# Spatial matrices, taps and norm gains turned by VectorE in squares of 32 instead of by TensorE

### What does this kernel compute?

```python
def chunked_gmlp(h, w_in, v_g, w_s, b_s, w_out):
    uv = jax.nn.gelu(h @ w_in)
    u, v = jnp.split(uv, 2, axis=-1)
    v = rms_norm(v.reshape(B, S, G_A, GD_A), v_g.reshape(G_A, GD_A))
    v = v.reshape(B, S // CHUNK, CHUNK, G_A, GD_A)
    w = w_s * causal[None]
    mixed = jnp.einsum('gts,bnsgd->bntgd', w, v) + b_s.T[None, None, :, :, None]
    return (u * mixed.reshape(B, S, D_A)) @ w_out

def conv_ffn(h, w_up, conv_w, conv_b, w_down):
    a = h @ w_up
    ap = jnp.pad(a, ((0, 0), (CONV_W - 1, 0), (0, 0)))
    c = conv_b + sum(ap[:, tap:tap + S] * conv_w[tap] for tap in range(CONV_W))
    gate, val = jnp.split(c, 2, axis=-1)
    return (jax.nn.silu(gate) * val) @ w_down

# in each layer
mix = chunked_gmlp(rms_norm(h, pre_mix_g[layer]), ...)   # or the attention
h = h + rms_norm(mix, post_mix_g[layer])
f = conv_ffn(rms_norm(h, pre_ffn_g[layer]), ...)
h = h + rms_norm(f, post_ffn_g[layer])
```

### What does the change do?

The turns by TensorE of the spatial matrices, the taps and the later gains are dropped, and with them the copies out of PSUM. VectorE transposes 32x32 squares within SBUF instead; the loads put each square where its transpose belongs, in pieces of 32 floats (128 bytes), in four loads for each matrix set, tap or gain vector (one for each 32 partitions). GpSimd issues 44 such loads after its first inverse root; all but the first wait for two memsets that VectorE does inside the third block of `gate_v`. VectorE waits for the spatial loads, and later for taps and gains, between units of the fourth block. The mask is applied after the transpose, to `ws_t`. The first gain vector (`mix_rows`) is still turned by TensorE. The tile of ones is dropped for one that existed.

```diff
+    SQ = 32
+    QUADS = P // SQ
+    CONV_ROWS = 2 * FT // TB
+    gain_rows = place("gain_rows", [P, 3, SQ], F32, arena + 40 * KB)
+    mix_rows = place("mix_rows", [2 * KT, P], F32, arena + 45 * KB)
+    conv_rows = place("conv_rows", [P, 2, TAPS + 1, TB, SQ], F32, arena + 41 * KB)
...
+    gains = sb("gains", [P, 3, SQ])
+    conv_cols = sb("conv_cols", [P, 2, TAPS + 1, TB, SQ])
...
-            pool.wait_ge(unit_used, RING)
-            pool.dma_start(ws_nat[:, :, :], a_w_spatial[0].rearrange("g t s -> t g s")).then_inc(spatial_loaded, 16)
-            for layer in range(2):
-                row = layer * (TAPS + 1)
-                pool.dma_start(conv_rows[0:2 * FT, row:row + TAPS, :], ffn_conv_w[layer].rearrange("t (f p) -> f t p", p=P)
-                               ).then_inc(taps_loaded, 16)
-                pool.dma_start(conv_rows[0:2 * FT, row + TAPS, :], ffn_conv_b[layer].rearrange("(f p) -> f p", p=P)
-                               ).then_inc(taps_loaded, 16)
-            pool.dma_start(gain_rows[2 * KT:4 * KT, :], pre_ffn_g.rearrange("l (k p) -> (l k) p", p=P)
-                           ).then_inc(gains_loaded, 16)
-            pool.dma_start(gain_rows[4 * KT:5 * KT, :], kv_norm_g.rearrange("(k p) -> k p", p=P)).then_inc(gains_loaded, 16)
+            pre_rsqrt(0)
             pool.dma_start(v_gain[:, :], a_v_norm_g[0:1, :].to_broadcast([P, D])).then_inc(v_gain_loaded, 16)
-            pre_rsqrt(0)
-            pool.wait_ge(spatial_loaded, 16)
-
-            pool.affine_select(out=ws_nat[:, :, :], in_=ws_nat[:, :, :], compare_op=ALU.is_ge, fill=0.0,
-                               base=0, pattern=[[0, G], [-1, P]], channel_multiplier=1).then_inc(spatial_masked, 1)
+            spatial_rows = a_w_spatial[0].rearrange("g t s -> (g t) s").rearrange("(n r) s -> r n s", r=SQ)
+            def load_spatial(q):
+
+                pool.dma_start(ws_nat[q * SQ:(q + 1) * SQ, :, :].rearrange("r g (n s) -> r (g n) s", s=SQ),
+                               spatial_rows[:, :, q * SQ:(q + 1) * SQ]).then_inc(spatial_loaded, 16)
+
+            def load_taps(layer, taps):
+                for tap in taps:
+                    from_row = ffn_conv_w[layer, tap] if tap < TAPS else ffn_conv_b[layer]
+                    tap_rows = from_row.rearrange("(r b p) -> r b p", b=TB, p=P)
+                    for q in range(QUADS):
+                        pool.dma_start(conv_rows[q * SQ:q * SQ + CONV_ROWS, layer, tap, :, :],
+                                       tap_rows[:, :, q * SQ:(q + 1) * SQ]).then_inc(taps_loaded, 16)
+
+            ffn_squares = pre_ffn_g.rearrange("l (k p) -> (l k) p", p=P)
+            kv_squares = kv_norm_g.rearrange("(k p) -> k p", p=P)
+            load_spatial(0)
+            pool.wait_ge(taps_cleared, 1)
+            for q in range(QUADS):
+                pool.dma_start(gain_rows[q * SQ:(q + 1) * SQ, 1, :], ffn_squares[:, q * SQ:(q + 1) * SQ]
+                               ).then_inc(gains_loaded, 16)
+                pool.dma_start(gain_rows[q * SQ:q * SQ + KT, 2, :], kv_squares[:, q * SQ:(q + 1) * SQ]
+                               ).then_inc(gains_loaded, 16)
+            load_spatial(1)
+            load_taps(0, range(0, 2))
+            load_spatial(2)
+            load_taps(0, range(2, TAPS + 1))
+            load_spatial(3)
+            load_taps(1, range(0, TAPS + 1))
+
+            pool.wait_ge(spatial_turned, 1)
+            pool.affine_select(out=ws_t[:, :, :], in_=ws_t[:, :, :], compare_op=ALU.is_ge, fill=0.0,
+                               base=0, pattern=[[0, G], [1, P]], channel_multiplier=-1).then_inc(ws_ready, 1)
...
-                if b == 2:
-                    act.wait_ge(spatial_turned, 1)
-                    act.copy(ws_t[:, :, :].rearrange("p (b g) s -> p b (g s)", b=4), ps[:, 4:8, :]
-                             ).then_inc(ws_ready, 1)
...
-            units(gate_v.unit(2), 0, U)
-            units(gate_v.unit(3), 0, RING)
-            dve.wait_ge(taps_turned, 1)
-            dve.tensor_copy(gains[:, 2 * KT:NGAIN], ps[:, 6, 2 * KT:NGAIN])
-            dve.tensor_copy(conv_cols[:, :, :, :].rearrange("p l t f -> p l (t f)"),
-                            ps[:, 4:6, 0:(TAPS + 1) * 2 * FT]).then_inc(taps_ready, 1)
-            units(gate_v.unit(3), RING, U)
+            units(gate_v.unit(2), 0, 1)
+
+            dve.memset(gain_rows[:, 2, :], 0.0)
+            dve.memset(conv_rows[:, :, :, :, :], 0.0).then_inc(taps_cleared, 1)
+            units(gate_v.unit(2), 1, U)
+            units(gate_v.unit(3), 0, 2)
+            dve.wait_ge(spatial_loaded, 16 * QUADS)
+            dve.transpose(ws_t[:, 0:G // 2, :].rearrange("p g t -> p (g t)"),
+                          ws_nat[:, 0:G // 2, :].rearrange("p g t -> p (g t)"))
+            units(gate_v.unit(3), 2, RING)
+            dve.transpose(ws_t[:, G // 2:G, :].rearrange("p g t -> p (g t)"),
+                          ws_nat[:, G // 2:G, :].rearrange("p g t -> p (g t)")).then_inc(spatial_turned, 1)
+            units(gate_v.unit(3), RING, RING + 2)
+            dve.wait_ge(taps_loaded, 16 * 2 * (TAPS + 1) * QUADS)
+            dve.wait_ge(gains_loaded, 16 * 2 * QUADS)
+            dve.transpose(gains[:, 1:3, :].rearrange("p c k -> p (c k)"),
+                          gain_rows[:, 1:3, :].rearrange("p c k -> p (c k)"))
+            dve.transpose(conv_cols[:, :, :, :, :].rearrange("p l t b r -> p (l t b r)"),
+                          conv_rows[:, :, :, :, :].rearrange("p l t b r -> p (l t b r)")).then_inc(taps_ready, 1)
+            units(gate_v.unit(3), RING + 2, U)
...
                 for m in range(TB):
-                    tile = i * TB + (part * FT + m)
-                    w = conv_cols[:, layer, tap, bass.ds(tile, 1)]
+                    row = bass.ds(i + part * FT // TB, 1)
+                    w = conv_cols[:, layer, tap, m, row]
...
             tokens_out(gate_v, 0, x_parts, x_ready, lambda u: UK * u + UK, t=0)
-            pe.wait_ge(spatial_masked, 1)
+            tokens_out(gate_v, 1, x_parts, x_ready, lambda u: UK * u + UK)
             pe.wait_ge(row_ready, 1)
-            for g in range(G):
-                tr = pe.transpose(ps[:, 4 + g // 4, (g % 4) * P:(g % 4 + 1) * P], ws_nat[:, g, :], ident[:, :])
-            tr.then_inc(spatial_turned, 1)
-            for hb in range(2):
-                tokens_out_block(gate_v, 1, hb, x_parts, x_ready, lambda u: UK * u + UK)
-                if hb == 0:
-
-                    pe.wait_ge(ws_ready, 1)
-                    pe.wait_ge(taps_loaded, 16 * 4)
-                    for row in range(2 * (TAPS + 1)):
-                        c = (row % (TAPS + 1)) * 2 * FT
-                        pe.transpose(ps[:, 4 + row // (TAPS + 1), c:c + 2 * FT], conv_rows[0:2 * FT, row, :],
-                                     ident[0:2 * FT, 0:2 * FT])
-                    pe.wait_ge(gains_loaded, 16 * 2)
-                    tr = pe.transpose(ps[:, 6, 0:NGAIN], gain_rows[0:NGAIN, :], ident[0:NGAIN, 0:NGAIN])
-                    tr.then_inc(taps_turned, 1)
-            pe.wait_ge(taps_ready, 1)
             with pe.Fori(0, gate_u.pairs) as i:
                 columns_out(gate_u, i, x_parts, x_ready, 0, flip=1)
...
             pe.wait_ge(v_normed, 3 * (U - RING))
+            pe.wait_ge(ws_ready, 1)
```

More of the change, by code:

```diff
@@ L146, in build_trunk @@
     ws_nat = place("ws_nat", [P, G, P], F32, arena + 32 * KB)
-    gain_rows = place("gain_rows", [P, P], F32, arena + 40 * KB)
-    conv_rows = place("conv_rows", [P, 2 * (TAPS + 1), P], F32, arena + 41 * KB)
+    SQ = 32
[4 more added lines that the diff above has]
+    conv_rows = place("conv_rows", [P, 2, TAPS + 1, TB, SQ], F32, arena + 41 * KB)
     g_parts = place("g_parts", [P, FT, 2, T], F32R, arena)
@@ L176, in build_trunk @@
     later = sb("later", [P, P], F32R)
-    ones = sb("ones", [P, P])
     row_scale = sb("row_scale", [P, T])
     mask = sb("mask", [P, P])
-    NGAIN = 5 * KT
-    gains = sb("gains", [P, NGAIN])
-    conv_cols = sb("conv_cols", [P, 2, TAPS + 1, 2 * FT])
+    assert 2 * KT == SQ and 2 * FT == TB * CONV_ROWS and FT % TB == 0
+    gains = sb("gains", [P, 3, SQ])
+    conv_cols = sb("conv_cols", [P, 2, TAPS + 1, TB, SQ])
     half_neg = sb("half_neg", [P, KT * NH])
@@ L195, in build_trunk @@
     PRE_GAIN = (0, 2 * KT, KT, 3 * KT)
-    KV_GAIN = 4 * KT
     KV_NORM = 2
@@ L221, in build_trunk @@
         ones_ready = sem("ones_ready")
-        spatial_masked = sem("spatial_masked")
+        taps_cleared = sem("taps_cleared")
         gains_turned = sem("gains_turned")
-        taps_turned = sem("taps_turned")
         spatial_turned = sem("spatial_turned")
@@ L419, in _ @@
             pool.memset(ident[:, :], 0.0).then_inc(constants, 1)
-            pool.memset(ones[:, :], 1.0).then_inc(constants, 1)
             pool.memset(mask[:, :], 1.0).then_inc(constants, 1)
-            pool.wait_ge(constants, 4)
+            pool.wait_ge(constants, 3)
+            pool.wait_ge(ones_ready, 1)
```

(31 more changed lines are left out.)

### Where does the old version spend its time?

One profiled execution on the slowest core, in us unless ns is written; L12 is line 12 of the kernel. 1 busy time (PEld: TensorE's weight loads), 2 busy tenths in 40 slices (PEclk: granted clock), 3 DMA queues, 4 the chain that ended last, 5 costly groups with the idle time before them and its releaser, 6 DMA issues.

```text
span 2150.4 us, 32197 instructions
## 1 busy us (share of the span) xinstructions
PE 2136.2 (99%) x11314; PEld 1831.5 (85%) x11314; DVE 1438.2 (67%) x1765; ACT 1015.2 (47%) x1168; POOL 33.5 (2%) x55
## 2 busy tenths in 40 slices
PE   9999999999999999999999999999999999999998
PEld 7888888888888888888888888888888888888887
DVE  6477478787777874444765674577877778774444
ACT  5444464444444444443644574464444444444342
POOL 1010000000000000000000000000000000000000
PEclk9999999999999999999999999999999999999999
DMA  8665556665666666556566544656666666666664
GB/s 282 186 186 176 177 179 197 191 186 177 203 188 192 186 199 206 193 186 194 177 189 191 174 153 154 206 169 194 186 178 201 190 190 186 180 222 194 194 192 151
DMA packets 209342, 406.26 MB, mean 189 GB/s; under 512 B 12593, under 2 KB 14737, under 8 KB 208625
## 3 DMA queue, kind: packets, MB, share of 16 engines
q1 hardware_dynamic: 207904, 398.51, 60.1%
q0 software_dynamic: 1312, 6.69, 0.9%
q10 hardware_dynamic: 48, 0.02, 0.0%
HBM read 403.06 MB, written 2.10 MB: 188 GB/s over the span
## 4 chain that ended last, share of the span: by engine, by line
PE 97%; DMA 1%; DVE 1%; issue 0%; ACT 0%; SPq 0%; POOL 0%; DVEq 0%; POOLq 0%; ACTq 0%
PE ps L1373 37%; PE ps L1376 18%; PE ps L1387 12%; PE ps L1389 12%; PE ps L1388 12%; PE ps L1340 1%; DMA raw<-in_a_w_in 1%; PE ps L1343 1%; PE ps L1303 0%; DVE w_lo L838 0%; PE ps L1306 0%; PE ps L1471 0%; PE ps L1561 0%; PE ps L1628 0%; PE ps L1599 0%
## 5 line engine op out<-in xcount | busy, mean ns | idle before, releaser
L838 DVE TENSOR_TENSOR w_lo<-raw,w_hi 128x1024 fp32r<-128x1024 f32 x750 | 915.0, 1226 | 652.3 <-ACT w_hi L499 647.1
L499 ACT CAST w_hi<-raw 128x1024 fp32r<-128x1024 f32 x750 | 782.3, 1049 | 946.4 <-PE ps L1376 528.8
L1373 PE MATMUL ps<-x_parts,w_hi 128*128 128x512 f32 x3136 | 1089.3, 394 | 0.0
L1376 PE MATMUL ps<-x_parts,w_lo 128*128 128x256 f32 x3136 | 869.7, 277 | 0.0
L1373 PEld LDWEIGHTS ps<-x_parts,w_hi 128*128 128x128 f32 x3136 | 588.1, 188 | 137.2
L1376 PEld LDWEIGHTS ps<-x_parts,w_lo 128*128 128x128 f32 x3136 | 589.1, 188 | 0.0
L1387 PE MATMUL ps<-w_hi,g_parts 128*128 128x512 f32 x704 | 274.0, 389 | 0.0
L1389 PE MATMUL ps<-w_hi,g_parts 128*128 128x512 f32 x704 | 273.9, 389 | 0.0
L1388 PE MATMUL ps<-w_lo,g_parts 128*128 128x512 f32 x704 | 273.9, 389 | 0.0
L1387 PEld LDWEIGHTS ps<-w_hi,g_parts 128*128 128x128 f32 x704 | 132.2, 188 | 27.6
L1389 PEld LDWEIGHTS ps<-w_hi,g_parts 128*128 128x128 f32 x704 | 132.2, 188 | 27.3
(11 more groups left out here) (170 smaller groups left out, 1715.4 us busy)
## 6 DMA issues: line engine op xcount, KB each, us to landing
raw<-in_ffn_w_up SPq DMA_DIRECT2D x352, 512.0 KB, 3.7
raw<-in_ffn_w_down SPq DMA_DIRECT2D x176, 512.0 KB, 4.5
raw<-in_a_w_in SPq DMA_DIRECT2D x62, 512.0 KB, 4.2
raw<-in_a_w_out SPq DMA_DIRECT2D x32, 512.0 KB, 4.5
raw<-in_b_w_q SPq DMA_DIRECT2D x32, 512.0 KB, 4.6
raw<-in_w_k SPq DMA_DIRECT2D x32, 512.0 KB, 4.6
raw<-in_w_v SPq DMA_DIRECT2D x32, 512.0 KB, 4.6
raw<-in_b_w_o SPq DMA_DIRECT2D x32, 512.0 KB, 4.4
```

The costliest lines, as they stand in the source:

```text
L499: act.copy(w_hi[:, slot, :, :], raw[:, slot, :, :]).then_inc(unit_hi, 1)
L838: dve.tensor_tensor(w_lo[:, slot, :, :], raw[:, slot, :, :], w_hi[:, slot, :, :].bitcast(F32), ALU.subtract).then_inc(unit_split, 1)
L1373: pe.matmul(ps[:, bank + m, :], w_hi[:, slot, kk, m * P:(m + 1) * P], src[:, kt, :, :].rearrange("p a t -> p (a t)"), start=first, stop=False,
L1376: mm = pe.matmul(ps[:, bank + m, 0:T], w_lo[:, slot, kk, m * P:(m + 1) * P], src[:, kt, HI, :], start=False, stop=last, skip_group_check=True)
```

### How long did it take before?

| | us |
|---|---|
| time, median of 3 (2151.77 to 2151.87) | 2151.83 |
| the profiled execution, its own time | 2152.46 |
| its span in the trace | 2150.4 |
| TensorE products busy in the span | 2136.2 (99%) |
| VectorE busy | 1438.2 (67%) |
| ScalarE busy | 1015.2 (47%) |
| GpSimd busy | 33.5 (2%) |
| DMA share from 20 to 30 and from 30 to 40 us | 0.83, 0.99 |
| GpSimd's time for one issue of the loads concerned | 0.49 to 1.35 |

### What was expected?

TensorE's first projection, its products back to back, was taken to bound the kernel where the change acts. Removing 1.67 + 0.63 + 0.16 + 1.15 = 3.6 us gave about 2148.2; predicted 2148.3 us, range 2147.0 to 2157.0.

### What happened to the run time?

The changed kernel takes 2147.47 us (median of 19 runs, 2146.48 to 2148.66) against 2151.56 us for the kernel before (19 runs, 2149.58 to 2153.28).

The account below looks back on a forecast made before the run.

Parts of the forecast that it names:

- The turns: On TensorE, sixteen spatial turns push the next product 1.67 us, nine of taps and gains 0.63, products behind 0.16 longer; removed.
- The stall of 1.15 us: GpSimd's masking at 40.43 us slows a split to 2.98 from 1.23 us, TensorE waits 1.15; all counted as gain.
- That the loads leave the crowded stretch: Loads leave the stretch from 20 to 40 us, where the DMA share is 0.83 to 0.99; second reason for the 1.15.
- The masking at its new time costs nothing: GpSimd's masking moves to a time when VectorE's splits are ahead; no cost was entered for it.
- VectorE's added work: Two memsets and four transposes, 1.2 us for each large one, some 5 us in all, held by VectorE's idle gaps.
- When the last spatial load lands: GpSimd's loads run from about 53 to 79 us; the last spatial one, issued near 70, takes 9.8 us, lands near 80.
- The edge: TensorE waits only if the last spatial load lands past about 82 us, since splits run about three units ahead.
- the way to the slow side: Small pieces slow or holding up weights: VectorE waits some 10 us beyond its lead, about 2160 us; slower given 0.24.

### Why was the prediction right, and where it was off?

The forecast was 2148.3 us for a kernel of 2151.83 us, from a sum of 3.6 us; measured were 2147.47 against 2151.56 us, ratio 0.9983 (0.9977 to 0.9989), 3.7 us. The main cause of the gain is that TensorE, busy 99% of the span, no longer makes the 25 turns, 2.46 us; a stall of 1.15 us that has gone with the masking and the early loads is the rest (1.43 us with the slower products behind it), less 0.2 us that a late split costs the new kernel.

**The turns, forecast 2.46 us from how far they pushed the products behind them: right.** With the turns alone put back into the changed kernel the time was 2149.81 us, 2.4 us above the changed kernel by the ratios (0.9994 and 0.9983). With nearly all of them done four times in the old kernel it was 2158.39 us, 6.9 us more, where the trace shows 7.06 us more between the turns and what follows. The price is the distance to the next product (1.67 us for sixteen, about 0.10 us each) and not their busy time (1.91 us) or the mean of one (272 ns), since they overlap.

**The stall of 1.15 us, forecast to go whole: right, and worth 1.43.** The products just behind the wait also start somewhat further apart, so that the two traces part by 1.43 us there. The stall isn't an accident of one trace: with the turns done four times and all else as in the old kernel it was 1.25 us. In the old kernel a split by VectorE took 2.98 us instead of 1.23 because GpSimd's masking of 2.0 us lay over it, and it began late because its weights had taken 11.0 us to land. With the masking alone moved the stall was gone (2150.11 us against 2151.24); with the loads other than the spatial one moved behind the masking it was gone too (2150.01 us). Each difference is about 1 us and its interval reaches 1.000, so for this part it is the trace, where the wait is there or isn't, that shows it. The forecast named the masking first and the DMA stretch as a second reason; the traces say that a wait of this size needed both, so removing either gives the same 1.15, and removing both gives it once.

**That the loads leave the crowded stretch: half right.** They left the stretch from 20 to 40 us and crowded the one from 37 to 49. There `v_gain` and the first spatial load made three units of weights land 10.9 to 11.2 us after their issue, as late as the unit behind the old stall. The masking no longer fell on it, and the split of the first of them ended at 51.55 us, 0.98 us before TensorE took the unit up. The forecast has no such near miss. Two more traces with the changed kernel's loads show it too, with 0.9 us to spare where the turns are back and 0.6 where the last spatial load is issued last; no run moved `v_gain` alone, so this is read from the waits.

**The masking at its new time costs nothing: right.** It again meets a split: two splits take 4.13 us together instead of 2.3 (84.72 us), one of them 3.0, and the masking takes 2.90 instead of 2.00. No product of TensorE waits for them.

**VectorE's added work, forecast as some 5 us in idle gaps: right.** Memsets of 0.09 and 0.91 us and transposes of 1.25, 1.24, 0.23 and 1.20 us make 4.9 us. A transpose of 128x1024 takes what a split of that size takes. Only the one behind the last spatial load touched TensorE, by 0.2 us.

**When the last spatial load lands, forecast near 80 us: met at about 80.1, but by errors that offset each other.** Issues were forecast from 53 to 79 us and ran from 55.7 to 81.3. They began 2.7 us late, because the memsets ahead of them stood behind a split whose weights came late in the newly crowded stretch. From there to the last spatial issue (70.99 us) it took 15.3 us instead of 17, and from issue to landing 9.1 instead of 9.8. So a quarter of the matrices in pieces of 128 bytes took nearly the 9.8 us of the whole in rows of 512. It isn't a fixed figure, as the four quarters took 7.4 to 11.1 us, and the one that was issued alone after all the tap loads 4.0. The forecast's times lie on the axis of the old trace less what it expected to gain; on that axis everything here is 1.4 us later (1.1 for the earlier opening and 0.3 for the slower products), so against TensorE the load landed at 81.5 and not at 80. VectorE asked for it at 74.1 us, 75.5 on the forecast's axis, where near 77 was forecast: without the sixteen turns its splits come 1.67 us earlier too.

**The edge, forecast at about 82 us and so 2 us behind the landing: this step was off.** The forecast doesn't say what it takes off for VectorE's work between the landing and the end of the split, which is the transpose and the split itself, 1.25 + 1.2 us. In the old trace TensorE takes that unit up here:

```profile
87.53 0.39 PE L1387 MATMUL ps<-w_hi,x_parts 128*128 128x512 f32 x1
```

Less the 3.6 us of the forecast's gain and less these 2.45 us, the edge is at 81.5 on its axis. So of its 2 us of room 0.5 were missing from the edge and 1.5 went with the later landing, and none was left. In the times of the changed trace, TensorE would have taken the unit up at 82.45 us (82.22 + 0.23), the edge is near 80.0, and the split ended near 82.5: the weight load waited 0.37 us and the products lost 0.2 us.

With that one load issued 8.4 us later (it landed 3.4 us later) TensorE waited 3.35 us, ran at half clock for 5.7 us after it, and the kernel took 2153.45 us, about 2 us more than the old one (ratio 1.0010, 1.0000 to 1.0019). So the way to the slow side that the forecast named, VectorE standing at the spatial wait beyond its lead, was real and nearer than 2 us of room suggest. Its price for a late load, 2160 us for some 10 us beyond the lead, has no term for the clock, which here added 2.7 us to a wait of 3.35. The landing differs from one execution to the next: in the trace of the changed kernel with the turns back the same load, issued at 69.91 us, landed at 76.3. None of the 19 executions of the changed kernel took more than 2148.66 us, 1.2 us above their median, so none fell over the edge by as much as 3 us; smaller losses can't be told apart in the times.

The 4.7 us between the two profiled spans isn't the gain: 1.1 us of it is a later start of the first turns in one of the traces, of a load that neither kernel changes.

### What carries over to other kernels?

On an engine that is busy 99% of the span, small work costs the distance by which it pushes the next instruction, whole; moving it to an engine with gaps gives all of it back, as long as that engine's lead covers not only the wait for the data but also the new work and the next piece of the old. Where a wait sits in the instruction stream of the engine that feeds the critical one, compare the landing with the feeder's deadline minus everything that it still has to do; here a wait of 3.35 us also cost TensorE's clock, and one of 1.15 us did not. A load that is moved out of a crowded stretch crowds another: look there at when the weights land. Two causes that meet in one stall are worth the stall once.

### What did the runs show of the hardware that was not expected?

**GpSimd and VectorE on SBUF.** A split (two inputs in SBUF) of 1.23 us takes 2.98 beside a masking of 2.00 us that began 0.11 us earlier; in the changed kernel, where a split began 0.15 us ahead of the masking, the masking takes 2.90 and the next split 3.0. The first to start seems to finish and the other to stand still for it: in four traces a split that began during a masking ended 1.08 or 1.09 us after the masking's end (42.43 and 43.52 us in the old kernel, 41.77 and 42.85 with the turns done four times, 61.47 and 62.55 with the masking late, 84.79 and 85.87 with the turns back). The Trainium skill, "SBUF — State Buffer", section "Who interferes with whom", has it that a VectorE instruction with two SBUF inputs contends with a GpSimd instruction that reads SBUF, that the port pair they share is an exclusive lock, and that the order of issue decides who blocks. By that rule the trace agrees: 1.23 + 2.0 - 0.1 = 3.1 against 2.98. An operation with one large input and a scalar (the scaling of the identity, two of 0.47 us together, 2.23 beside a masking) was held up too.

**Small pieces.** From 60 to 82 us of the changed kernel, queues (packets, MB, share of 16 engines):

```profile
q1 hardware_dynamic: 2176, 4.19, 67.4%
q0 software_dynamic: 1380, 1.16, 29.7%
```

An engine moves 4.19 MB / (0.674 x 16 x 22 us) = 17.7 GB/s of weights while it is busy with them, and 1.16 MB / (0.297 x 16 x 22 us) = 11.1 GB/s of the pieces of 128 bytes. The weights' loads of that stretch took 7.2 us in the median, against 3.8 in the same stretch of the old kernel. It isn't the queue: in the old kernel with only the spatial load ahead of the masking, from 20 to 40 us, the same GpSimd queue moved its 1.05 MB in rows of 512 bytes at 1.05 / (0.163 x 16 x 20 us) = 20.1 GB/s, and the weights' queue 3.91 MB at 20.0 (share 0.612). The Trainium skill, "DMA: Bandwidth & Descriptors", section "Specifications", has 512 bytes as the least transfer for full rate. The trace agrees in direction, and shows a price of 1.6 for a byte in pieces of 128.

**The clock after a wait.** TensorE's wait of 1.15 us in the old kernel left the granted clock at 1.00 (from 41 to 58 us); after the wait of 3.35 us it was at 0.51 for 5.7 us.
